# A streamed-weight decoder step on eight cores: nine landing places and six low parts become one store of 15 halves

## The edit

The landing places and the low parts become one store of 15 places. `raw` and `w_lo` are two names for the same memory: `raw` is set up in a scope of its own that is left at once, and `w_lo`, of the same size, takes the same addresses. VectorE's subtraction for half hf reads `raw` and writes its result into the same place. The place of a half is then free when TensorE is done with it, whether it is native or split, and every load waits for that: `half_done` of the half 15 before. `w_hi` keeps its six places, and order, split, and matmuls stay as they are.

```diff
-RAW = 9
+RAW = 15
 PARTS = 6
 AHEAD = PARTS // 2 - 1
...
-        raw = sb("raw", [P, RAW, HALF])
+        with ExitStack() as landing:
+            scope.append(landing)
+            raw = sb("raw", [P, RAW, HALF])
+            scope.pop()
+        w_lo = sb("w_lo", [P, RAW, HALF], F32R)
...
         w_hi = sb("w_hi", [P, PARTS, HALF], F32R)
-        w_lo = sb("w_lo", [P, PARTS, HALF], F32R)
...
                 if hf >= RAW:
-                    last = hf - RAW
-                    if last in SPLIT_OF:
-                        sp.wait_ge(lo_ready, SPLIT_OF[last] + 1)
-                    else:
-                        sp.wait_ge(half_done, last + 1)
+                    sp.wait_ge(half_done, hf - RAW + 1)
...
                 pe.wait_ge(lo_ready, p + 1)
-                return w_hi[:, p % PARTS, :], w_lo[:, p % PARTS, :]
+                return w_hi[:, p % PARTS, :], w_lo[:, (2 * n + half) % RAW, :]
...
-                    tt(w_lo[:, p % PARTS, :], raw[:, hf % RAW, :], w_hi[:, p % PARTS, :].bitcast(F32), ALU.subtract)\
+                    tt(w_lo[:, hf % RAW, :], raw[:, hf % RAW, :], w_hi[:, p % PARTS, :].bitcast(F32), ALU.subtract)\
                         .then_inc(lo_ready, 1)
```

## The program it belongs to

```python
h = layer_norm(h, ln_in_w, ln_in_b)
proj = u @ w_in                     # cb cc cx q k v g a1 ga gb, 2048 x 16400
conv_out, conv_new = short_conv(cc * cx, conv_state, conv_w)
y_a = cb * conv_out
o, gla_new = gla_sequence(heads(q) * DK**-0.5, heads(k), heads(v), heads(gk), gla_state, n_lead)
m = sigmoid(ga) * y_a + sigmoid(gb) * (norm(o) * silu(g))
h = layer_norm(ALPHA * h + m @ w_o, ln1_w, ln1_b)
f = square(relu(h @ w1)) @ w2       # 2048 x 8192 and back
h = layer_norm(ALPHA * h + f, ln2_w, ln2_b)
```

## Baseline

| | |
|---|---|
| median of 3 runs | 968.73 us (967.35 to 972.4) |
| the profiled execution, its own time | 964.2 us |
| its span on the slowest core (core 1) | 962.4 us |
| spans of the eight cores | 950.6 to 962.4 us |
| busy on core 1: TensorE, VectorE, ScalarE, GpSimd | 859.0, 611.2, 520.3, 47.7 us |
| memory traffic of core 1 | 295.93 MB, mean 307 GB/s |
| granted TensorE clock of the cores | 0.953 to 0.967 |

### Its profile

One profiled execution on the slowest core, in us unless ns is written; L12 is line 12 of the kernel. 1 busy time (PEld: TensorE's weight loads), 2 busy tenths in 40 slices (PEclk: granted clock), 3 DMA queues, 4 the chain that ended last, 5 costly groups with the idle time before them and its releaser, 6 DMA issues.

```text
span 962.4 us, 9851 instructions; the slowest of 8 cores (950.6 to 962.4 us)
## 1 busy us (share of the span) xinstructions
PE 859.0 (89%) x3502; PEld 525.9 (55%) x3502; DVE 611.2 (64%) x740; ACT 520.3 (54%) x595; POOL 47.7 (5%) x92
## 2 busy tenths in 40 slices
PE   6999998899999999989988879889898888788895
PEld 4655766767777665445456545455555434343443
DVE  5396488657667656665778775655556665555555
ACT  1464757455555555445567645555555555455442
POOL 2000000000000000010220001000000000000000
PEclk9999999899999999998988879989999999999897
DMA  9898899789999978999999979999999999999992
GB/s 277 292 324 289 263 315 298 239 282 323 306 333 308 329 244 259 343 310 312 319 323 344 322 248 327 341 328 337 331 332 334 332 334 325 342 327 341 327 337 103
DMA packets 82081, 295.93 MB, mean 307 GB/s; under 512 B 9221, under 2 KB 10006, under 8 KB 82032
## 3 DMA queue, kind: packets, MB, share of 16 engines
q1 hardware_dynamic: 80560, 290.26, 91.8%
q0 software_dynamic: 1472, 5.04, 1.5%
HBM read 292.57 MB, written 2.69 MB: 307 GB/s over the span
## 4 chain that ended last, share of the span: by engine, by line
DMA 41%; PE 37%; DVE 12%; ACT 6%; issue 2%; SPq 1%; ACTq 0%; DVEq 0%
DMA raw<-in_w 39%; PE dbank L585 12%; DVE w_lo L1043 8%; PE dbank L588 6%; PE dbank L589 6%; ACT w_hi L843 5%; PE tbank L706 2%; DMA x_pre<-in_x_pre 1%; PE dbank L646 1%; PE dbank L647 1%; PE dbank L648 1%; DMA raw<-in_w_vs 1%; PE g L792 1%; PE g L613 1%; PE g L770 1%
## 5 line engine op out<-in xcount | busy, mean ns | idle before, releaser
L1043 DVE TENSOR_TENSOR w_lo<-raw,w_hi 128x1024 fp32r<-128x1024 f32 x410 | 493.5, 1224 | 287.2 <-ACT w_hi L843 280.9
L843 ACT ACTIVATE w_hi<-raw 128x1024 fp32r<-128x1024 f32 x410 | 428.9, 1057 | 295.5 <-DMA raw<-in_w 260.1
L588 PE MATMUL dbank<-w_hi,act_s 128*102 128x512 f32 x476 | 216.0, 454 | 10.5 <-DVE w_lo L1043 10.1
L589 PE MATMUL dbank<-w_lo,act_s 128*102 128x512 f32 x476 | 196.9, 414 | 0.0
L585 PE MATMUL dbank<-raw,act_s 128*102 128x512 f32 x392 | 178.6, 599 | 0.0
L588 PE MATMUL dbank<-w_hi,big 128*102 128x512 f32 (+1 forms) x240 | 106.3, 443 | 28.6 <-DVE w_lo L1043 26.5
L588 PEld LDWEIGHTS dbank<-w_hi,act_s 128*102 128x102 f32 x476 | 84.2, 177 | 58.8 <-DVE w_lo L1043 18.8
L585 PEld LDWEIGHTS dbank<-raw,act_s 128*102 128x102 f32 x392 | 66.0, 171 | 87.0 <-issue 82.6
L589 PEld LDWEIGHTS dbank<-w_lo,act_s 128*102 128x102 f32 x476 | 84.4, 177 | 34.0 <-issue 8.6
L589 PE MATMUL dbank<-w_lo,big 128*102 128x512 f32 (+1 forms) x240 | 96.7, 403 | 0.0
L588 PEld LDWEIGHTS dbank<-w_hi,big 128*102 128x102 f32 (+1 forms) x240 | 40.7, 170 | 77.1 <-DVE w_lo L1043 51.9
(11 more groups left out here) (249 smaller groups left out, 594.1 us busy)
## 6 DMA issues: line engine op xcount, KB each, us to landing
raw<-in_w SPq DMA_DIRECT2D x544, 512.0 KB, 10.6
raw<-in_w_vs SPq DMA_DIRECT2D x4, 512.0 KB, 10.4
z<-in_s POOLq DMA_DIRECT2D x4, 512.0 KB, 10.8
out_gla_s<-z POOLq DMA_DIRECT2D x4, 512.0 KB, 7.4
x_pre<-in_x_pre SPq DMA_DIRECT2D x4, 480.0 KB, 9.7
mask_core<-in_masks POOLq DMA_DIRECT2D x1, 380.5 KB, 8.6
x_own<-in_x_own SPq DMA_DIRECT2D x1, 304.0 KB, 3.1
out_y<-on SPq DMA_DIRECT2D x4, 72.0 KB, 1.7
```

Of the source, the lines that this page charges most:

```text
L588: nc.tensor.matmul(bank[0:n, :], tokens[:, kt, :], hi[:, cols], start=first, stop=False)
L589: ins = nc.tensor.matmul(bank[0:n, :], tokens[:, kt, :], lo[:, cols], start=False, stop=last)
L843: nc.scalar.activation(w_hi[:, p % PARTS, :], raw[:, hf % RAW, :], ACT.Copy).then_inc(hi_ready, 1)
L1043: tt(w_lo[:, p % PARTS, :], raw[:, hf % RAW, :], w_hi[:, p % PARTS, :].bitcast(F32), ALU.subtract)\
```

## A guess before measuring

Near its transfer bound, TensorE pacing until 376 us: load 211 at 380.6 + 530.4 loads + 12.6 state + 16.8 tail gives 940.4 us span, 22 less (early gaps -1, late halts +1); median 946, range 938 to 960.

## Timing with the edit

The kernel now needs 1.4% less time.

The changed kernel takes 955.19 us (median of 4 runs, 953.68 to 956.39), the kernel before beside it 968.67 (967.35 to 972.4). The ratio is 0.9855, with a 95% interval of 0.9829 to 0.9881: faster by 1.5%, some 14 us, where 22.4 were forecast. The median forecast was 946 with a range of 938 to 960. In the profiled execution (956.39 us) the spans of the cores run from 945.5 to 954.6 us, and core 7 is the slowest. Core 1 has 949.5 us, against 962.4 before.

A forecast was written before the change was run, and what follows sets the result against it.

The forecast's parts named there:

- The turn and the hole: At 376 us TensorE's pace yields to transfers, load 211 lands 14.3 us earlier; first layer norm's 6.5 us DMA gap goes.
- the tail: From the last load's landing to the end of the kernel: 16.8 us without loads, said to stay.
- early gaps: TensorE's gaps from 96 to 126 us may shrink: 1 us gained, bounds 0 and 3.
- nothing changes: Rival: the deeper store meets the same 333 GB/s and transfers stay hidden as before; 964 to 973 us, 4%.
- Costs at nothing: Subtraction over its input, unchanged arithmetic and the loads' new wait were each put at no cost.
- The new wait: Load k waits for TensorE to finish half k-15; costed at nothing, bounds 0 and 3.1 us once.
- lead at the turn, 14.3 us: Around 376 us, load 211 was to land at 380.6 us instead of 394.9, with 15 places.
- The price of a half, 1.574 us: After the turn each 0.524 MB load costs 1.574 us at 333 GB/s; 337 loads make 530.4 us.
- Core 2 close to core 1 afterwards: Core 2, fastest before and with less to win, should end close to core 1.
- More than forecast: Rival: the first 376 us shorten too, as ScalarE and VectorE start earlier; below 938 us, 7%.
- Lead partly lost: Rival: TensorE paces the second half, so half the lead (7 us) goes and the hole stays; 960 us, 10%.
- slower: Rival: the fuller queue reads at a lower rate, a half taking 1.66 us; 975 us, 4%.

The follow-up runs named there:

- store9: The changed kernel with 9 places instead of 15, every load still waiting for TensorE: 975.21 us, ratio 1.0054 to the kernel before.
- nostate: The changed kernel with GpSimd's state loads and stores cut to 8 of 512 columns, results wrong: 942.57 us, ratio 0.9723 to the kernel before.
- before_again: The kernel before, unchanged, profiled a second time and timed in more rounds: 970.13 us, ratio 1.0018.
- cap8: The changed kernel with at most eight loads in flight on SP's queue: 954.64 us, ratio 0.9848 to the kernel before.
- cap6: The changed kernel with at most six loads in flight on SP's queue: 956.54 us, ratio 0.9861 to the kernel before.

## Afterwards

### Why the prediction was right in its mechanism and too high in its gain

**The turn and the hole: right.** The gain came where the sum had put it, in the loads that go out before TensorE stops setting the pace and in the hole at the layer norm. Before 376 us TensorE's pace stayed, as forecast, and the tail did too (16.5 for 16.8). The 1 us for early gaps did not come: TensorE is done with half 196 at 376.1 us in the mean, against 376.2. By the Trainium skill (Perfetto Trace Analysis, What "DMA-bound" means), which the rival "nothing changes" cites, large descriptors are what matter where the DMA engines are the bound. Here the time fell by 14 us with them left alone: SP's queue moved 290.26 MB in 80560 packets before and after.

**Costs at nothing: right.** The write over the input is free (1223 ns). TensorE's work is the same. The new wait, costed at nothing to 3.1 us, held no load back: the old reach was 9 to 15 halves and never more, and with 15 places the reach is 14 to 15 throughout. The 5.4 us of store9 are what the same rule costs with nine places, and do not bear on this term. But the working behind it was off: an old reach "between 9 halves and 15 to 17" was 10.4 in the mean.

**The term "lead at the turn, 14.3 us": too large by half.** Measured 7.1 on core 1 (394.9 to 387.8) and 7.5 in the mean. TensorE was done with half 196 on time and the load went out on time. It then took 11.4 us and not the 4 that I gave it. The 3.2 us of rows 7 belonged to a load that found the engines free, and this one did not: two state transfers (3.15 us at the forecast's price; by nostate 4.5 from issue to landing) and the load just ahead of it were under way, and those behind it soon followed. The old landing at 394.9 had two state transfers ahead of it as well (issued at 375.2 and 376.0, landed by 388.8), so the sum set a landing with them against one without. Its size alone should have warned: 14.3 us are nine halves, and the change adds six places. The 3.15 us are no real loss against the sum, which had them later. The other 4 are; within them the rate from 378 to 388 was 302 GB/s at share 1.02, which is 1 us less than 333 would give, and the rest I have not split.

**The price of a half, 1.574 us: too low by 0.7%.** 1.585 to 1.587 us is usual as a mean of the cores, in the kernel before (before_again) as after; 337 x 0.012 is 4 us. On core 1 the rate of 331 GB/s makes it 1.584, so 3.4 us, and a share of 0.92 from 900 to 932 makes up to 2.6 us that no term held (the like stretch before, 912.6 to 944.6 us, has 0.96, so half of it was there already).

**The sum again, on core 1.** Forecast last landing 923.6, measured 933.0, so 9.4 us late: 4.05 at the turn (7.2 less the state's 3.15), and 5.4 after it, which the two items above cover (545.2 us from load 211 to the last landing, against 530.4 and six state transfers of 1.574). The span came out at 949.5 for 940.4. The measured median, 955.19, lies above the 940 to 953 that the forecast gave its own mechanism. It lies within the full range only since that took in half of a lost lead, and the cause named for that did not come. That the median missed by about the same, 9.2 us, is partly luck, as two things cancel: the slowest core is 5.1 us above core 1, but the profile before had been 4.5 us below its median.

**Core 2 close to core 1 afterwards:** 953.2 and 949.5 us. The two have changed places. The fast core 2 of the first profile was an accident of that execution (957.7 in before_again), and a difference between cores in one profile should not have been given a cause.

**The rivals.** "More than forecast" did not come. "Lead partly lost" has the right size at the turn, 7 us, but its cause is not there: TensorE's waits did not grow, share is 1.00 from 396 on and the hole is closed. "Nothing changes" and "slower" fall, the latter with cap8 and cap6 too.

**What stays open.** Why one execution of the same kernel reads 0.7% faster than another. Why the empty stretch at 376 us is on some cores and not on others. How the last 4 us at the turn divide. Whether a store above 15 would bring more: with 9, 12 and 15 places it goes 14.8, then 5.2 us, and a sixteenth was not tried.

### What to carry to other kernels

Where a stretch paced by compute hands over to one paced by transfers, the depth of the landing store times the time per half bounds the head start, and memory that two buffers hold in turn can become that depth. A landing time taken as a mark holds what other queues had in flight at that moment, so place their transfers in time first. Take the price of a transfer from more than one execution. Once the store is deep enough, the next gain is in the stretch where the engines of DMA still have gaps: here 13 us by taking some of TensorE's work out of it. And hold a sum against a simple bound: six more places cannot give a lead of nine halves.

### What the runs showed of the hardware

With at most 6, 8 or 14 loads of 512 KB under way on one queue, time to landing was 9.3, 12.4 and 17.2 us at one rate, 331 to 332 GB/s on core 1 with all eight cores at work. SP's issue of a load took 328 ns in the median with up to 11 under way, itself included, 1.15 us with 12 and 1.32 us with 13; the longest took 4.3 us (all cores of the kernel after).

GpSimd's state loads did not get later behind the longer queue of SP: 10.8 us to landing before and 10.7 after, while SP's own went from 10.6 to 17.0. Its four stores took 9.0 for 7.4. By the Trainium skill (DMA: Bandwidth & Descriptors, Queues, rings and completion order) each DMA engine takes packets from the rows that have work in turn; the trace agrees for the loads, with 10.7 us.
